# Memory layer: key scaling, state updates and output gating move to GpSimd, twelve squares to ScalarE

**Trace summary.** The page is one execution under the profiler, slowest core; times in us unless marked ns, Lnnn a source line. Parts: engine busy times, 40 slices in busy tenths (PEclk is TensorE's granted clock), DMA queues, the critical chain, the costliest instruction groups (busy, mean ns, idle before and its releaser), DMA issues. The chain is left out here.

```text
span 2340.7 us, 29336 instructions
## 1 busy us (share of the span) xinstructions
PE 2219.3 (95%) x10325; PEld 1191.5 (51%) x10326; DVE 1207.0 (52%) x2804; ACT 586.7 (25%) x1412; POOL 59.6 (3%) x125
## 2 busy tenths in 40 slices
PE   7999899999999989999999999999999999999997
PEld 3546685478744558777777733333333323333332
DVE  3988468444885783636743353443334333343334
ACT  3018442443122363346332320000000000010001
POOL 0001000000000000002001000000000000000000
PEclk9999999999999999999999899999999999999999
DMA  9671035302467003331240489989989998998998
GB/s 398 240 284 36 1 144 189 108 1 71 175 259 287 1 1 108 108 108 37 73 163 18 180 317 422 421 354 422 421 367 422 421 422 367 421 422 367 422 421 337
DMA packets 110135, 569.67 MB, mean 243 GB/s; under 512 B 11840, under 2 KB 13632, under 8 KB 51424
## 3 DMA queue, kind: packets, MB, share of 16 engines
q1 hardware_dynamic: 110048, 568.53, 60.7%
HBM read 567.45 MB, written 1.05 MB: 243 GB/s over the span
## 5 line engine op out<-in xcount | busy, mean ns | idle before, releaser
L3003 PE MATMUL PS<-BIG,PW 128*64 128x512 f32 x2304 | 514.7, 594 | 15.4 <-DMA BIG<-in_w 14.9
L3003 PEld LDWEIGHTS PS<-BIG,PW 128*64 128x64 f32 x2304 | 161.3, 137 | 353.9 <-issue 299.9
L3249 DVE TENSOR_SCALAR PW<-PS 128x512 f32<-128x512 f32 x36 | 24.9, 692 | 495.8 <-PE PS L3003 495.8
L3051 PE MATMUL PS<-BIG,PW 128*64 128x512 f32 x1152 | 255.4, 595 | 8.6 <-ACT PW L2874 8.6
L405 DVE SCALAR_TENSOR_TENSOR BIG<-BIG,COND_ROWS 128x1024 f32<-128x1024 f32 x128 | 153.4, 1220 | 24.3 <-DMA BIG<-in_w_ada_columns 24.0
L3051 PEld LDWEIGHTS PS<-BIG,PW 128*64 128x64 f32 x1152 | 79.3, 137 | 161.0 <-issue 142.4
L2855 ACT COPY BIG<-PS 128x512 f32<-128x512 f32 x37 | 21.6, 585 | 554.3 <-PE PS L2978 554.3
L1161 PE MATMUL PS<-HT,BIG 128*128 128x512 f32 (+1 forms) x448 | 152.0, 501 | 0.0
L1161 PEld LDWEIGHTS PS<-HT,BIG 128*128 128x128 f32 x448 | 85.1, 190 | 65.3 <-issue 60.3
L687 PE MATMUL PS<-HT,BIG 128*128 128x256 f32 x512 | 111.6, 379 | 1.4 <-PEq L890 1.4
L1556 PE MATMUL PS<-BIG,HT 128*128 128x512 f32 x256 | 110.0, 592 | 0.0
(11 more groups left out here) (537 smaller groups left out, 3125.0 us busy)
## 6 DMA issues: line engine op xcount, KB each, us to landing
BIG<-in_w SPq DMA_DIRECT2D x384, 1024.0 KB, 16.3
BIG<-in_l_w_ada_columns SPq DMA_DIRECT2D x40, 1024.0 KB, 7.2
BIG<-in_l_w_in SPq DMA_DIRECT2D x19, 2048.0 KB, 8.4
BIG<-in_w_ada_columns SPq DMA_DIRECT2D x24, 1024.0 KB, 7.2
BIG<-in_l_w_out SPq DMA_DIRECT2D x8, 2048.0 KB, 8.9
BIG<-in_w_in SPq DMA_DIRECT2D x7, 2048.0 KB, 8.2
BIG<-in_l_w_ada SPq DMA_DIRECT2D x4, 2048.0 KB, 17.1
BIG<-in_w_out SPq DMA_DIRECT2D x2, 2048.0 KB, 8.5
```

The lines of the kernel that those rows point to most:

```text
L3003: ins = nc.tensor.matmul(PS[64 * g:64 * g + 64, 4 + half, :], xt[:, c % 4, c // 4, :], W[:, c, half * F + g * 512:half * F + g * 512 + 512 ...
L3051: ins = nc.tensor.matmul(PS[64 * g:64 * g + 64, 7, :], at_[:, k % 4, k // 4, :], W[:, 8 + k // 2, k % 2 * D + g * 512:k % 2 * D + g * 512 ...
```

**Starting point.**

| what | value |
|---|---|
| time, median of 3 runs | 2340.42 us (2338.57 to 2343.52) |
| the profiled execution, its time and span | 2342.56 us, 2340.7 us |
| TensorE busy, share of the span | 2219.3 us, 95% |
| VectorE, ScalarE, GpSimd busy in the span | 1207.0, 586.7, 59.6 us |
| the units | from 791.2 us to 869.3 us of the span |
| a unit of step 0; of steps 1 and 2; of step 3 | 2.06; 2.49; 2.40 us |
| VectorE: key scaling L1906, state update L1944, gating in a unit L1949 | 0.28, 0.48, 0.42 us each |
| ScalarE: decay L1855, state product L1875, turned copy L1880 | 0.40, 0.48, 0.27 us each |
| the finish: ScalarE's three SiLUs; table load; small root | 1.67; 1.28; 0.20 us |
| the finish: last product of the units to the first turn L2033 | 868.3 to 877.2 us |

**Task.**

```python
def mlstm_chunkwise(q, k, v, i_pre, f_pre, state, need_out):
    ...
    e_end = jnp.exp(w_end - m_loc[..., None])
    c_loc = jnp.einsum('bhcs,bhcsv,bhcsk->bhcvk', e_end, v, k)
    ...
    def step(carry, inp):
        ...
        new = (a[..., None, None] * c_prev + bb[..., None, None] * c_l, ...)
    ...
    s_qk = jnp.einsum('bhctd,bhcsd->bhcts', q, k) * jnp.exp(log_d - m_t[..., None])
    num = (jnp.einsum('bhcts,bhcsv->bhctv', s_qk, v)
           + a_t[..., None] * jnp.einsum('bhcvk,bhctk->bhctv', c_st, q))
    ...
    out = num / jnp.maximum(jnp.abs(den), jnp.exp(-m_t))[..., None]

def finish(hsum, o, z):
    hh = hh * jax.nn.sigmoid(o).reshape(b, n, C_HEADS, C_V_DIM)
    hh = rmsnorm(hh, g_head.reshape(C_HEADS, C_V_DIM)).reshape(b, n, C_WIDTH)
    return (hh * jax.nn.silu(z)) @ w_out
```

**Patch.** Key scaling and the state updates of steps 1 and 2 go to GpSimd; the update, one VectorE instruction before, becomes a product and a sum with a wait between them. VectorE keeps the copy of step 0. GpSimd also gates fifteen of the sixteen pieces once its state work is done, chunks 2, 3, 1 and then three heads of chunk 0; ScalarE squares twelve of them in the last seven units, one or two per unit, each followed by a wait for itself. In the finish VectorE gates one piece and squares four, and the scaling of the sixteen pieces is split eight and eight.

```diff
-            early_pieces = [(n, h) for n in (2, 1) for h in range(H)]
-            last_units = N - len(early_pieces)
+            early_pieces = [(n, h) for n in (2, 3, 1) for h in range(H)]
+            late_pieces = [(0, h) for h in range(H - 1)]
+            last_units = N - 8
...
# ScalarE, in the units
+                    def pieces_of(i):
+                        a, b = i - last_units - 1, i - last_units
+                        return range(12 * a // 7, 12 * b // 7)
...
+                        if i == last_units:
+                            act.wait_ge(*at("e_ready", n_state))
                         if i > last_units:
-                            piece = i - last_units - 1
-                            act.wait_ge(*at("i_ready", piece + 1))
-                            act_chain.add(square_piece(*early_pieces[piece], added[:, 0:DV] if piece % 2 else ke_flat))
+                            for piece in pieces_of(i):
+                                act.wait_ge(*at("piece_gated", piece + 1))
+                                act_chain.link(act, square_piece(*early_pieces[piece], added[:, 0:DV]))
                         if i == N - 1:
-                            act.wait_ge(*at("i_ready", len(early_pieces)))
-                            act.wait_ge(act_chain.sem, act_chain.n)
-                            square_piece(*early_pieces[-1], added[:, 0:DV])
                             for m in range(2, 4):
...
# VectorE, in the units: end_keys and the gating go, of the state update the copy stays
-                            else:
-                                dve.wait_ge(*at("g_ready", upto(i, "inter") + 1))
-                                nc.vector.scalar_tensor_tensor(st, st, flat(keep)[:, c:c + 1], added, ALU.mult, ALU.add).then_inc(
-                                    S["e_ready"].sem, 1)
-                        if i >= last_units:
-                            pn, ph = early_pieces[i - last_units]
-                            dve.wait_ge(*at("heads_taken", last_at[(pn, ph)] + 1))
-                            nc.vector.tensor_tensor(gated(pn, ph), gated(pn, ph), og[:, pn, ph * DV:(ph + 1) * DV], ALU.mult).then_inc(
-                                S["i_ready"].sem, 1)
+                        if j == 0:
+                            dve.wait_ge(*at("c_ready", upto(i, "state") + 1))
+                            nc.vector.tensor_copy(state[:, 4 * d + h, :], added).then_inc(S["e_ready"].sem, 1)
...
+                @block.gpsimd
+                def _(pool):
+                    def end_keys(i):
...
+                            nc.gpsimd.tensor_tensor(ke[:, s % 2, :], ktok[:, order[d][j], h, :], flat(eend)[:, c:c + 1].to_broadcast([P, P]),
+                                                    ALU.mult).then_inc(S["b_ready"].sem, 1)
+
+                    def update_state(i):
+                        j, d, h = units[i]
+                        if j in (1, 2):
+                            c = 16 * d + 4 * j + h
+                            st = state[:, 4 * d + h, :]
+                            pool.wait_ge(*at("g_ready", upto(i, "inter") + 1))
+                            pool_chain.link(pool, nc.gpsimd.tensor_tensor(st, st, flat(keep)[:, c:c + 1].to_broadcast([P, DV + 1]), ALU.mult))
+                            pool.wait_ge(*at("c_ready", upto(i, "state") + 1))
+                            nc.gpsimd.tensor_tensor(st, st, added, ALU.add).then_inc(S["e_ready"].sem, 1)
+
+                    def gate_piece(n, h):
+                        pool.wait_ge(*at("heads_taken", last_at[(n, h)] + 1))
+                        nc.gpsimd.tensor_tensor(gated(n, h), gated(n, h), og[:, n, h * DV:(h + 1) * DV], ALU.mult).then_inc(
+                            S["piece_gated"].sem, 1)
+
+                    end_keys(0)
+                    for i in range(N):
+                        if i + 1 < N:
+                            end_keys(i + 1)
+                        update_state(i)
+                    for n, h in early_pieces + late_pieces:
+                        gate_piece(n, h)
...
# the finish
-            by_scalar = {0: (2, 3), 1: (2, 3), 2: (0, 1, 2, 3), 3: (0, 1, 2, 3)}
+            by_scalar = {h: (2, 3) for h in range(H)}
...
-                    for n in (3, 0):
-                        x = hs[:, n, :, :].rearrange("p h v -> p (h v)")
-                        nc.vector.tensor_tensor(x, x, og[:, n, :], ALU.mult).then_inc(S["a_ready"].sem, 1)
-                    dve.wait_ge(*at("a_ready", 2))
+                    dve_chain.link(dve, nc.vector.tensor_tensor(gated(0, H - 1), gated(0, H - 1), og[:, 0, (H - 1) * DV:H * DV], ALU.mult))
                     for n, h in own:
...
-                    dve.wait_ge(*at("squares_ready", H))
...
-                    nc.scalar.activation(rr[:, 0:1], ones[:, 0:1], ACT.Sqrt)
-                    act.wait_ge(*at("a_ready", 1))
-                    for h in range(H):
-                        square_piece(3, h, squares[:, 3, h, :]).then_inc(S["squares_ready"].sem, 1)
+                    act_chain.link(act, nc.scalar.activation(rr[:, 0:1], ones[:, 0:1], ACT.Sqrt))
```

More of the change, by code:

```diff
@@ L278, in layers_and_experts_kernel @@
                  "scores_ready max_ready shift_ready heads_copied exp_ready scores_used probs_ready probs_turned turned_copied heads_ready "
-                 "heads_taken rows_copied columns_ready columns_taken h_ready normed_ready residual_ready a_ready b_ready c_ready d_ready e_ready f_ready g_ready i_ready j_ready k_ready later_rows_scaled").split()
+                 "heads_taken rows_copied columns_ready columns_taken h_ready normed_ready residual_ready a_ready b_ready c_ready d_ready e_ready f_ready g_ready i_ready j_ready k_ready piece_gated later_rows_scaled").split()
         S = {n: sem(n) for n in names}
@@ L1898, in _ @@
                 def _(dve):
[L1899 to L1907, removed]
                     def combine(i):
@@ L1923, in combine @@
                             nc.vector.scalar_tensor_tensor(w, src, r, w, ALU.mult, ALU.add).then_inc(S["heads_taken"].sem, 1)
-                    end_keys(0)
                     for i, (j, d, h) in enumerate(units):
                         c = 16 * d + 4 * j + h
-                        if i + 1 < N:
-                            end_keys(i + 1)
                         dve.wait_ge(*at("scores_ready", i + 1))
@@ L1963, in _ @@
                     combine(N - 1)
+                @block.gpsimd
+                def _(pool):
+                    def end_keys(i):
+                        j, d, h = units[i]
+                        if j < 3:
+                            s = upto(i, "state")
+                            if s >= 2:
+                                pool.wait_ge(*at("d_ready", s - 1))
+                            c = 16 * d + 4 * j + h
+                            nc.gpsimd.tensor_tensor(ke[:, s % 2, :], ktok[:, order[d][j], h, :], flat(eend)[:, c:c + 1].to_broadcast([P, P]),
+                                                    ALU.mult).then_inc(S["b_ready"].sem, 1)
+                    def update_state(i):
+                        j, d, h = units[i]
+                        if j in (1, 2):
+                            c = 16 * d + 4 * j + h
+                            st = state[:, 4 * d + h, :]
[14 more added lines that the diff above has]
+                        gate_piece(n, h)
@@ L1965, in memory_layer @@
             for n, k in (("scores_ready", N), ("exp_ready", N), ("a_ready", N), ("b_ready", n_state), ("c_ready", n_state),
                          ("d_ready", n_state), ("e_ready", n_state), ("f_ready", n_inter), ("g_ready", n_inter),
-                         ("probs_turned", N), ("turned_copied", N), ("heads_ready", N), ("heads_taken", N), ("i_ready", 8)):
+                         ("probs_turned", N), ("turned_copied", N), ("heads_ready", N), ("heads_taken", N), ("piece_gated", 15)):
                 S[n].passed(k)
@@ L2034, in _ @@
                         ins.then_inc(S["transposed"].sem, 1)
-            for n, k in (("a_ready", 2), ("b_ready", 4), ("c_ready", 12), ("squares_ready", H), ("inverse_ready", 1), ("rstd_ready", 1),
+            for n, k in (("b_ready", 8), ("c_ready", 8), ("inverse_ready", 1), ("rstd_ready", 1),
                          ("transposed", KT), ("transposed_taken", KT)):
```

**Effect.** Run time stayed within half a per cent, up by 0.24%.

The kernel takes 2345.36 us (median of 7 runs, 2340.09 to 2349.28) against 2340.42 us before: ratio 1.0024, 95% interval 1.0013 to 1.0035, about 5 us slower. The profiled execution took 2343.1 us with a span of 2341.3 us.

The account below looks back on a forecast made before the run. TensorE was taken to bound the first three quarters of the units, a ScalarE-VectorE loop of 2.40 us the last eight. Terms -2.2 + 1.9 + 0.3 + 0.2 summed to about nothing: 2339.9 us, range 2336.5 to 2344.

Parts of the forecast that it names:

- GpSimd keeps pace, and the middle units stay bound by TensorE: First three quarters of the memory layer's units: GpSimd needs 2.0 us and some wait against TensorE's 2.49 us unit.
- 0.76 us: Memory layer's units: assumed time of each of the two GpSimd state operations per unit, beside 0.46 us of keys.
- The gating that leaves the last units gains nothing: Last eight units: gating ran beside ScalarE's state copy, so the loop stays 2.40 us without it.
- Squares that wait for themselves cost 0.86 us each, +2.2 us in all: Last units, ScalarE: two squares make a unit 2.87 us; four units add 1.9 us, the last unit 0.3.
- The 0.37 us of idle in the old trace: ScalarE's wait for itself after a square, seen at one place in the old kernel, assumed for each square.
- The finish saves 2.2 us: Finish behind the units: 4.85 us before; ScalarE's three SiLUs, table load and root still need 3.2 us; 2.2 us saved.
- The first key on GpSimd costs 0.2 us: Memory stage: making the first key on GpSimd adds 0.2 us.
- The stated way to the other side: GpSimd a third slower beside busy VectorE, unit 2.8 us; ScalarE waits, sixteen units lose 0.3 us each: 2345.5 us; slower 0.08.

**Why the prediction was wrong.**

The forecast was 2339.9 us, no change; the kernel took 2345.36 us, 5 us slower. The main cause: VectorE operations with both tensors in SBUF that begin while GpSimd reads SBUF stand until GpSimd's running operation ends (a hold, below), on the loop that sets the length of a unit, one of the recurrence's 32 parts. The sixteen units with state work on GpSimd went from 39.9 to 43.9 us, the two beside eight gatings in one go from 4.2 to 7.7 us, and the finish gave 2.8 us back: +4.7 us in the traced stage, against 4.9 us between the medians.

- **GpSimd keeps pace, and the middle units stay bound by TensorE.** The first half was right: keys took 0.40 us and the two state operations 0.66 and 0.70, shorter than assumed. The second half is the step that failed. It took VectorE's durations from a stretch in which GpSimd was idle, and held them for fixed. A sum of one column went from 0.16 to 0.38 us on average, ending with GpSimd's operation to within 0.02 us. With three such small operations rewritten to one tensor input, the same work on GpSimd cost 3.0 us less in these units and 2.3 us less in the next two. With 52 unrelated GpSimd products that nobody waits for, put beside the old kernel, its units went from 2.49 to 4.1 us; with 120 GpSimd fills, which read nothing, they stayed at 2.49.
- **The trace of the old kernel showed it, in another stage.** Beside the GpSimd sums from which the forecast took its 0.76 us, VectorE's products of two tensors in SBUF take 0.95 us, and 0.42 us just before:

```profile
305.83 0.42 DVE L492 TENSOR_TENSOR BIG<-BIG,PW 128x256 f32<-128x256 f32 x1
306.27 4.19 POOL L461 TENSOR_TENSOR BIG<-BIG 128x256 f32<-128x256 f32 x5 [46.08 <-ACT BIG L448]
...
307.20 0.95 DVE L492 TENSOR_TENSOR BIG<-BIG,PW 128x256 f32<-128x256 f32 x1
```

- **Why freeing VectorE did not pay for it.** The units have a loop of 2.40 us, read from those of step 3: combination, ScalarE's state copy, four small operations of the divisor, the next combination. Key scaling, state update and gating ran in the shadow of ScalarE's copy or of TensorE; taking them away shortened nothing. The divisor and the combination are the loop, and just these are held. With 0.1 us between 2.40 and TensorE's 2.49, a hold of half a microsecond goes straight into the unit: after the change most units of steps 1 and 2 alternate between 2.5 and about 3.0 us.
- **The gating that leaves the last units gains nothing.** Right for six of them: 2.40 us each, before and after. Not seen was that GpSimd would do the first eight pieces without a pause as soon as its state work ended, so that three operations in each of two units waited for a gating of 0.70 us. With the state work back on VectorE and only the gatings on GpSimd these two units still took 6.9 us.
- **Squares that wait for themselves cost 0.86 us each, +2.2 us in all.** Wrong. Two squares follow each other after 0.54 us, ScalarE still waits for the combination, and the last units did not grow. The 0.37 us of idle in the old trace was a single case; in the new one such waits leave 0.03 us. What made it is open.
- **The finish saves 2.2 us.** Right: from the start of the three SiLUs to the first scaling it went from 5.62 to 3.45 us, and ScalarE's SiLUs, table load and root are what it waits for. Another 0.4 us fell behind that point, where the scaling is now split eight and eight, and 0.2 us before it: 2.8 us from the last turned copy to the projection.
- **The first key on GpSimd costs 0.2 us.** It cost nothing measurable: from the stage's first instruction to the first turned copy it took 2.15 us before and 2.16 after.
- **The stated way to the other side.** It named 2345.5 us, GpSimd beside a busy VectorE and a collision of the two, but had GpSimd stretched by a third and ScalarE waiting for the state. In the trace ScalarE never waits for GpSimd there; VectorE is the one that is held. That its number lies so near the measured one is luck. It was given a chance of 0.08.

The Trainium skill has the rule on the page SBUF — State Buffer, section Who interferes with whom: "A DVE instruction with two SBUF inputs contends with a GpSimd instruction that reads SBUF", and not with one that only writes it. This case's traces agree on both halves: a sum of one column took 0.156 us alone, 0.645 us beside the 52 products, which read, and 0.153 us beside the fills. The same section lets `tensor_scalar`, in a mode that uses both ports, contend with GpSimd too; the 0.28 to 0.35 us of key scaling beside fills, and the 0.80 us of a combination of 0.35 us beside the gatings, agree, though no row names the mode. The rule would have changed the sum: with four contending operations a unit on a loop with 0.1 us to spare, the middle units could not have been counted as unchanged.

What stays open: the kernel with state work back on VectorE and only the gating on GpSimd had a stage of 91.6 us in two traces, as before, but a median of 2344.2 us over ten runs, 3.4 us above the kernel before. So the stage's +4.7 us is shown and repeats; that the 4.9 us between the medians are this stage's alone is likely, but not shown.

**What to carry to other kernels.**

Before moving work from VectorE to GpSimd, list VectorE's operations that stay: those with two tensors in SBUF, however small, will each stand behind a GpSimd operation that reads SBUF if they begin while it runs, so a sum of 128x1 can cost 0.7 us. What counts is whether they lie on the loop that sets the pace, not how much busy time VectorE loses. Where they do, give them one tensor input and a per-partition scalar (0.214 us here for 128x1, against 0.16 for two inputs that nothing holds), or a PSUM input. Spread GpSimd's operations: back to back, eight gatings caught nearly every such operation of two units (+2.7 us with nothing else on GpSimd), while one gating a unit in the last six units cost nothing, since it began as a combination ended and its own end fell into the next sum's 0.16 us. That shorter GpSimd operations would hold less follows from this, but was not run. A trace in which the two engines already run side by side, in any stage, shows the size of a hold beforehand.

**What the runs showed of the hardware that was not expected.**

- A hold shows as a longer duration of the held VectorE operation, not as idle time: 0.16 us became 0.54, 0.66 and 0.70 for operations of 128x1, each with its end within 0.02 us of the end of a GpSimd operation. Busy shares count it as work.
- The three 128x1 operations as `tensor_scalar` take 0.214 us in place of 0.16, but never more beside GpSimd (0.216 at most).
- GpSimd is held in its turn: its state product took 0.61 us in some units and up to 0.86 us in others, where a combination of VectorE had begun just before it and kept its 0.48 us. Which of the two begins first decides which is held:

```profile
812.17 0.48 DVE L1918 SCALAR_TENSOR_TENSOR BIG<-PW,SM,BIG 128x256 f32<-128x256 f32 x1
812.26 0.86 POOL L1963 TENSOR_TENSOR PW<-PW,SM 128x257 f32<-128x257 f32 x1 [0.80 <-PE PS L1835]
```

- The pattern repeats: two traces of the changed kernel agree on nearly every unit to 0.02 us, while the runs differ by several microseconds before and behind the stage.
